# Layer 0's modulation blocks by four column groups of TensorE's array, their four partial rows added by one matmul; x loaded ahead of the last two blocks

## The chip, the cores and the metric

The kernel runs as one program on one core of a Trainium2 chip. Its engines are TensorE (PE, with its weight loads apart as PEld), VectorE (DVE), ScalarE (ACT), GpSimd (POOL) and SyncE (SP), which here only issues DMAs. The metric is the device time of one execution in microseconds, as the median of several runs. Before the change it is 2294.83 us (3 runs, 2293.36 to 2297.54).

## What is computed

Two layers of a diffusion backbone over 256 latent and 256 context tokens of width 1024. All of it is in fp32. Each layer is a mixer and a mixture of experts, and each of the two is preceded by a norm whose result is shifted and scaled, and followed by a gated add. Shift, scale and gate come from one vector per stream, `c` for the latent tokens and `c_ctx` for the context:

```python
cs = jax.nn.silu(c)            # (1, 1024)
ccs = jax.nn.silu(c_ctx)       # (1024,)
for l in range(2):
    ml = (cs @ w_mod[l] + b_mod[l])[:, None, :]      # w_mod[l]: 1024 x 6144
    mc = ccs @ w_mod[l] + b_mod[l]
    sh1, sc1, g1, sh2, sc2, g2 = jnp.split(ml, 6, axis=-1)
    csh1, csc1, cg1, csh2, csc2, cg2 = jnp.split(mc, 6, axis=-1)
    hl = modulate(rms_norm(x, g_mix[l]), sh1, sc1)
    hc = modulate(rms_norm(ctx, g_mix[l]), csh1, csc1)
    ...                                              # mixer, gated add, norm, experts, gated add
```

The change concerns `ml` and `mc` of layer 0 alone: two rows of 1024 numbers times a matrix of 1024 x 6144, 25 MB that are read once and nothing can start without.

## The kernel before

The program is a row of stages, and in each stage every engine has its own list of instructions, written out by hand; semaphores order the engines against each other. At a stage's end `end_stage` makes four engines (all but SP) wait for each other. The first stage, mod0, is the modulation of layer 0.

**The loop over blocks.** `w_mod` is cut into 12 blocks of 512 columns, 2 MB each. A block lies in one of two slots of `stream` ([128, 2, 8, 512]): partition p holds rows 8p to 8p+7 of the matrix. For block n = 2i + j (slot j) the engines do this:

- SP (`load_block`, L447 to L450) waits on `stream_free` until the slot's last block has been used, then issues one DMA of 2 MB, in pieces of 2 KB.
- PE (L1066 to L1071) waits for the landing (`stream_ld0` or `stream_ld1`), then runs `product`: 8 matmuls, one for each k, that accumulate in bank B[j]. The weights held in the array are `csT[:, k, :]`, 128 x 2 (SiLU of c and c_ctx), and the block's 512 columns move through. The last one frees the slot. One such fp32 matmul stands in the trace as two, each with its weight load.
- ACT (L837 to L844) copies the two rows of the bank into `mod_stage`, issues a DMA that stores them in `mod_dram`, and waits until the store has landed before it goes on.

**Around the loop.** SP's list is: c and c_ctx, blocks 0 and 1, the table of constants `con`, 17 small loads, the router's two, blocks 2 to 11, then x and ctx into `X`, then `mod_cols` (shift and scale, read back from `mod_dram` a column per partition, in two halves that wait for 4 and for 10 stored blocks), then the first two blocks of the next projection's weights (each waits for its slot), then the gate rows. After its last block ACT waits for the small loads and for X, computes the squares of the norm (L804, four tiles), and the stage ends. The next stage, norm1, needs `rstd` from GpSimd, scales and turns the tiles on PE, and writes hT; then the projection (proj0) begins on PE.

Of the kernel before, what the change touches and what calls it, by code (L numbers as in the profile page):

```python
# [70 lines left out]
for _l in range(DEPTH):  # L71
# [5 lines left out]
CONSTS = ["ident", "swap", "cos", "sin", "tri_le", "tri_ge", "tri_lt", "ones", "mask_lo", "mask_hi",  # L77
          "iota", "rowid", "pcol"]
CWID = dict(cos=SEQ, sin=SEQ, rowid=NT * TOPK, pcol=1)

# [10 lines left out]
def const_table():  # L91

    at, n = const_columns()
    t = np.zeros((P, n), np.float32)

    def put(name, a):
        t[:, at[name][0]:at[name][1]] = a

    r = np.arange(P)
    put("ident", np.eye(P))  # L100
    put("swap", np.eye(P)[(r // 64) * 64 + (r % 64 + 32) % 64])
    half = 16
    inv = (np.float32(10000.0) ** (-np.arange(half, dtype=np.float32) / np.float32(half))).astype(np.float32)
    tok = np.arange(SEQ)
    row, col = (tok // GRID_W).astype(np.float32), (tok % GRID_W).astype(np.float32)
    ang = np.concatenate([row[:, None] * inv, col[:, None] * inv], axis=-1).astype(np.float32)
    put("cos", np.cos(ang).T[r % 32])
    put("sin", np.sin(ang).T[r % 32] * np.where(r % 64 < 32, -1.0, 1.0)[:, None])
    a, b = r[:, None], r[None, :]
    put("tri_le", a <= b)  # L110
    put("tri_ge", a >= b)
    put("tri_lt", a < b)
    put("ones", 1.0)
    put("mask_lo", np.where(b < a, NEG, 0.0))
    put("mask_hi", np.where(b > a, NEG, 0.0))
    put("iota", np.broadcast_to(b, (P, P)))
    k = np.arange(NT * TOPK)[None, :]
    put("rowid", ((k // TOPK) * P + a) * TOPK + k % TOPK + 1)
    put("pcol", a)
    return t  # L120

# [3 lines left out]
V_ROWS = 84  # L125
N_SMALL = 1 + 2 * DEPTH + 7 + 6


def build(nc, a, out):
    at, ncon = const_columns()  # L130
    ctx = ExitStack()
    with ctx:
# [20 lines left out]
        craw = sb("craw", [P, 2, KD])  # L153
        csT = sb("csT", [P, KD, 2])
        gvec = sb("gvec", [P, 2, DEPTH, KD])
# [38 lines left out]


        gate_rows = [G, G]
        gate_bias = [wd[:, 1], G[:, :, 1, :]]
# [248 lines left out]
        def _(sp):  # L446
# [66 lines left out]
            w_mod = a["w_mod"][0].rearrange("(p k) n -> p k n", k=KD)  # L513
            for j in range(2):
                load_block(j, j, w_mod[:, :, j * 512:j * 512 + 512])

# [3 lines left out]

            small_load(con[:], a["con"])
            for l in range(DEPTH):
# [14 lines left out]
            for l in range(DEPTH):  # L537
# [7 lines left out]
                if l == 0:  # L545
                    with sp.Fori(1, 6) as i:
                        for j in range(2):
                            load_block(i * 2 + j, j, w_mod[:, :, bass.ds(i * 1024 + j * 512, 512)])
                    sp.dma_start(X[:, 0:NL, :], a["x"][0].rearrange("(t p) d -> p t d", p=P)).then_inc(S("ld_x"), 16)
                    sp.dma_start(X[:, NL:NT, :], a["ctx"][0].rearrange("(t p) d -> p t d", p=P)).then_inc(S("ld_x"), 16)  # L550
                    for half in range(2):
                        load_mod(0, half)
# [88 lines left out]
        def _(pool):  # L641
# [7 lines left out]
            def add_gates(l, gis):  # L649
# [3 lines left out]
                for gi in gis:  # L653
                    for s in range(2 - l):
                        link(pool.tensor_tensor(G[:, gi, s, :], gate_rows[l][:, gi, s, :], gate_bias[l][:, gi, :], ALU.add), "gates_ready")

# [4 lines left out]

            link(pool.memset(half_exp[:], -0.5))
            for l in range(DEPTH):
                nt = NT if l == 0 else NL
# [133 lines left out]
        def _(act):  # L798
# [35 lines left out]
            act.wait_ge(S("ld_c"), 32)  # L834
            link(act.activation(csT[:].rearrange("p k s -> p s k"), craw[:], ACT.Silu), "c_silu")

            with act.Fori(0, 6) as i:  # L837
                for j in range(2):

                    act.wait_ge(S("stream_free"), i * 2 + (j + 3))  # L840
                    act.activation(mod_stage, B[j][0:2, :], ACT.Copy).then_inc(S("mod_moved"), 1)
                    act.wait_ge(S("mod_moved"), i * 2 + (j + 3))
                    act.dma_start(mod_dram[0, :, bass.ds(i * 1024 + j * 512, 512)], mod_stage).then_inc(S("mod_stored"), 16)
                    act.wait_ge(S("mod_stored"), i * 32 + (j * 16 + 16))  # L844
            act.wait_ge(S("ld_small"), 16 * N_SMALL)
# [180 lines left out]
        def _(pe):  # L1026
# [14 lines left out]
            def mod1(j):  # L1041
# [3 lines left out]
                pe.wait_ge(S("mod_moved"), 14 + j - 1)  # L1045
                product(mod1_bank(j)[0:2, :], [(csT[:, k, :], W[:, k, :]) for k in range(KD)]).then_inc(S("mod1_mm"), 1)
                pe.drain().then_inc(S("stream_free"), 1)
# [11 lines left out]
            pe.sem_inc(S("stream_free"), 2)  # L1059
            pe.wait_ge(S("c_silu"), 1)  # L1060
            for l in range(DEPTH):
                nt = NT if l == 0 else NL
                cat = catA if l == 0 else catC
                if l == 0:

                    with pe.Fori(0, 6) as i:  # L1066
                        for j in range(2):
                            pe.wait_ge(S(f"stream_ld{j}"), i * 16 + 16)

                            pe.wait_ge(S("mod_moved"), i * 2 + (j + 1))  # L1070
                            product(B[j][0:2, :], [(csT[:, k, :], stream[:, j, k, :]) for k in range(KD)]).then_inc(S("stream_free"), 1)  # L1071
                    pe.wait_ge(S("ld_small"), 16 * N_SMALL)
# [925 lines left out]
```

## Time and profile before

| what | us |
|---|---|
| median of 3 runs | 2294.83 |
| the profiled execution | 2298.84 |
| its span, first to last instruction | 2297.0 |
| PE busy | 2018.5 (88% of the span) |
| DVE, ACT, POOL busy | 650.7, 356.7, 300.4 |
| moved by DMA | 578.72 MB |

The span is cut into 40 slices of 57.4 us on the page; the first two hold the stage that is changed. PE's busy time counts what the engine had in flight, and a matmul's end is modelled, so a busy PE is not a fast one. `PEclk` or the granted clock is the share of full speed that the throttle granted: 1.00 is 2.4 GHz, 0.50 is 1.2 GHz. An engine with `q` behind its name (SPq, ACTq) stands for its sequencer, which issues DMAs.

### The profile page before, as it was taken

To read this page: it belongs to the slowest core of one execution; us is meant where nothing else is said; L and a number is where in the kernel's file an instruction comes from. 1 tells how busy PE (TensorE), PEld (TensorE's weight loads), DVE (VectorE), ACT (ScalarE), POOL (GpSimd) and SP (SyncE) were. 2 spreads that over 40 slices of the span, in tenths; PEclk is the share of its full clock that TensorE was granted. 3 is DMA by queue.
4 is the path that set the end of the run, shared out by engine and by line. 5 is a ranking of instruction groups with operands and counts; after the bars stand their busy time and mean duration, and the time that the engine had idled before them with its cause. 6 is when DMAs were issued, how large, how long until landed. Compare 5 with 4: busy or idle time off the path is not lost. (4 is left out here: it accounts for less than half of the span.)

```text
span 2297.0 us, 25308 instructions
## 1 busy us (share of the span) xinstructions
PE 2018.5 (88%) x8843; PEld 1232.5 (54%) x8843; DVE 650.7 (28%) x1251; ACT 356.7 (16%) x661; POOL 300.4 (13%) x433
## 2 busy tenths in 40 slices
PE   7879799986999999999976998666689999999995
PEld 1134246453666666666644443343466666666672
DVE  0010655147111111111145005564621111111114
ACT  0020632030111111111122001400101111111111
POOL 0020000001221111212101000030122122221210
PEclk9989997988999999999986998878789999999997
DMA  7831340125799999999956323201479999999984
GB/s 245 290 141 55 110 147 1 37 92 221 279 417 408 397 385 397 390 376 385 370 240 223 110 73 136 103 1 37 162 280 381 386 393 370 391 369 365 390 344 180
DMA packets 143277, 578.72 MB, mean 252 GB/s; under 512 B 31348, under 2 KB 36808, under 8 KB 91000
## 3 DMA queue, kind: packets, MB, share of 16 engines
q1 hardware_dynamic: 115480, 527.54, 58.6%
q0 software_dynamic: 27648, 50.39, 5.8%
q8 instruction: 31, 0.51, 0.1%
q14 instruction: 22, 0.18, 0.0%
q10 hardware_dynamic: 96, 0.10, 0.0%
HBM read 573.65 MB, written 54.62 MB: 274 GB/s over the span
## 5 line engine op out<-in xcount | busy, mean ns | idle before, releaser
L1034 PE MATMUL B<-con,R 128*128 128x128 f32 (+1 forms) x1235 | 205.9, 302 | 82.0 <-DVE R L1483 23.1
L1034 PEld LDWEIGHTS B<-con,R 128*128 128x128 f32 (+1 forms) x1235 | 177.5, 193 | 181.6 <-issue 128.4
L1030 PE MATMUL B<-wg,R 128*128 128x256 f32 x1024 | 247.7, 398 | 27.9 <-DMA wu<-in_w_e_up 25.0
L1923 DVE TENSOR_TENSOR R<-R,B 128x256 f32<-128x256 f32 x96 | 40.4, 421 | 680.8 <-ACT R L1002 680.8
L1030 PEld LDWEIGHTS B<-wg,R 128*128 128x128 f32 x1024 | 200.2, 201 | 59.1 <-issue 28.8
L1030 PE MATMUL B<-hT,stream 128*128 128x512 f32 (+1 forms) x592 | 227.5, 545 | 4.5 <-DVEq L326 3.2
L1030 PE MATMUL B<-wu,R 128*128 128x256 f32 x1024 | 231.5, 379 | 0.0
L1030 PE MATMUL B<-wd,R 128*128 128x512 f32 x512 | 230.5, 593 | 0.0
L1394 PE MATMUL B<-stream,R 128*64 128x256 f32 x2048 | 228.1, 381 | 0.0
L1030 PE MATMUL B<-stream,csT 128*2 128x512 f32 x384 | 177.2, 619 | 38.2 <-DMA stream<-in_w_mod 29.0
L760 POOL DMA_INDIRECT y_rows<-R,sca_i x96 | 97.7, 1018 | 851.6 <-DVE R L1917 839.6
L1030 PEld LDWEIGHTS B<-wu,R 128*128 128x128 f32 x1024 | 194.6, 190 | 26.5
L1394 PEld LDWEIGHTS B<-stream,R 128*64 128x64 f32 x2048 | 144.2, 137 | 73.2
L1030 PEld LDWEIGHTS B<-hT,stream 128*128 128x128 f32 x592 | 113.7, 194 | 114.8 <-issue 106.5
L1002 ACT ACTIVATE R<-B 128x256 f32<-128x256 f32 x96 | 36.9, 384 | 842.2 <-PE B L1030 575.2
L1917 DVE COPY R<-B 128x512 f32<-128x512 f32 x96 | 66.4, 692 | 275.6 <-PE B L1030 178.3
L1030 PEld LDWEIGHTS B<-wd,R 128*128 128x128 f32 x512 | 92.4, 190 | 92.6 <-issue 92.6
L1030 PEld LDWEIGHTS B<-stream,csT 128*2 128x2 f32 x384 | 31.9, 87 | 181.1 <-issue 163.1
L1420 PE MATMUL B<-hT,R 128*64 128x512 f32 x512 | 116.9, 599 | 1.8 <-DVE R L1929 1.8
L660 POOL TENSOR_TENSOR small<-small,half_exp 128x4 f32<-128x4 f32 (+1 forms) x9 | 7.9, 882 | 837.0 <-DVE small L1482 837.0
L1492 DVE COPY R<-B 128x512 f32<-128x512 f32 (+2 forms) x75 | 47.3, 631 | 243.4 <-PE B L1030 225.8
L743 POOL DMA_INDIRECT R<-h_rows,gat_i x96 | 100.0, 1041 | 83.2 <-POOL gat_i L740 82.1
(211 smaller groups left out, 1651.5 us busy)
## 6 DMA issues: line engine op xcount, KB each, us to landing
wg<-in_w_e_gate SPq DMA_DIRECT2D x64, 1024.0 KB, 10.3
wu<-in_w_e_up SPq DMA_DIRECT2D x64, 1024.0 KB, 19.8
wd<-in_w_e_down SPq DMA_DIRECT2D x64, 1024.0 KB, 21.7
stream<-in_w_e_gate SPq DMA_DIRECT2D x64, 1024.0 KB, 11.1
stream<-in_w_e_up SPq DMA_DIRECT2D x64, 1024.0 KB, 20.4
hT<-in_w_e_down SPq DMA_DIRECT2D x64, 1024.0 KB, 15.6
stream<-in_w_mod SPq DMA_DIRECT2D x24, 2048.0 KB, 8.7
R<-y_rows SPq DMA_DIRECT2D x24, 1024.0 KB, 7.8
```

Of the source, the lines that this page charges most:

```text
L660: pool.tensor_tensor(rstd[:, 0:n], ss[:, 0:n], half_exp[:, 0:n], ALU.pow).then_inc(S("rstd"), 1)
L743: pool.indirect_dma_start(out=xg[:, slot, :], out_offset=None, in_=h_rows, in_offset=bass.IndirectOffsetOnAxis(gat_i[:, slot:slot + 1], 0) ...
L760: pool.indirect_dma_start(out=y_rows, out_offset=bass.IndirectOffsetOnAxis(sca_i[:, slot:slot + 1], 0), in_=ysb[:, slot, :], in_offset=Non ...
L1002: act.activation(sg[:, slot, :], B[2 + slot][:, 0:DE], ACT.Silu).then_inc(S("sg_ready"), 1)
L1030: ins = pe.matmul(out, lhsT, rhs, start=(start and n == 0), stop=(n == len(pairs) - 1))
L1034: return pe.transpose(out, in_, C["ident"][0:n, 0:n])
L1394: ins = pe.matmul(B[2 + slot][64 * h:64 * h + 64, c0:c0 + DE], xgT[:, slot, k * P + 64 * h:k * P + 64 * h + 64], w[2 + h][:, k, :], start= ...
L1420: ins = pe.matmul(B[6 + h][64 * m:64 * m + 64, :], actT[:, slot, j * P + 64 * m:j * P + 64 * m + 64], w_down[2 + m][:, j, cols], start=(j ...
L1492: link(dve.tensor_copy(dst, x), name)
L1917: dve.tensor_copy(ysb[:, slot, 512:1024], B[7][:, :]).then_inc(S("y_dve"), 1)
L1923: dve.tensor_tensor(act_[:, slot, :], sg[:, slot, :], B[2 + slot][:, DE:2 * DE], ALU.mult).then_inc(S("act_ready"), 1)
```

## The change

**PE.** `csT` becomes 32 columns wide, of which 30 are zero. The 8 matmuls of a block are written in two rounds of four; matmul g of a round puts its result on partitions 32g to 32g+31 of the bank, so that it uses the 32 columns of the array that belong to them. After the second round the bank holds four partial pairs of rows, which have to be added. The slot is freed here. ACT copies the whole bank to `mod_parts` (a part of hT that nothing uses yet), and a further matmul with the constant `fold` (128 x 2, ones where the partition is 0 or 1 modulo 32) adds them into bank B[2+j].

**ACT.** Per block one more copy (128 x 512), then the copy of two rows as before. The wait for a store stands ahead of the next copy into `mod_stage` instead of behind the store. The first pair of blocks is written out ahead of the loop.

**SP.** `con` is loaded between blocks 0 and 1, and PE waits for it before its first block. x and ctx are loaded ahead of blocks 10 and 11.

```diff
-CWID = dict(cos=SEQ, sin=SEQ, rowid=NT * TOPK, pcol=1)
+CWID = dict(cos=SEQ, sin=SEQ, rowid=NT * TOPK, pcol=1, fold=2)
...
+    put("fold", a % 32 == np.arange(2)[None, :])
...
-        csT = sb("csT", [P, KD, 2])
+        csT = sb("csT", [P, KD, 32])
...
+        mod_parts = hT[:, 0:2, :]
...
-            for j in range(2):
-                load_block(j, j, w_mod[:, :, j * 512:j * 512 + 512])
+            load_block(0, 0, w_mod[:, :, 0:512])
+            sp.dma_start(con[:], a["con"]).then_inc(S("ld_con"), 16)
+            load_block(1, 1, w_mod[:, :, 512:1024])
...
-            small_load(con[:], a["con"])
...
-                    with sp.Fori(1, 6) as i:
+                    with sp.Fori(1, 5) as i:
                         for j in range(2):
                             load_block(i * 2 + j, j, w_mod[:, :, bass.ds(i * 1024 + j * 512, 512)])
                     sp.dma_start(X[:, 0:NL, :], a["x"][0].rearrange("(t p) d -> p t d", p=P)).then_inc(S("ld_x"), 16)
                     sp.dma_start(X[:, NL:NT, :], a["ctx"][0].rearrange("(t p) d -> p t d", p=P)).then_inc(S("ld_x"), 16)
+                    for j in range(2):
+                        load_block(10 + j, j, w_mod[:, :, 5120 + j * 512:5632 + j * 512])
...
+            link(pool.memset(csT[:], 0.0))
...
-            link(act.activation(csT[:].rearrange("p k s -> p s k"), craw[:], ACT.Silu), "c_silu")
-            with act.Fori(0, 6) as i:
+            act.wait_ge(S("pool_chain"), 2)
+            link(act.activation(csT[:, :, 0:2].rearrange("p k s -> p s k"), craw[:], ACT.Silu), "c_silu")
+            def mod0_pair(i):
                 for j in range(2):
                     act.wait_ge(S("stream_free"), i * 2 + (j + 3))
-                    act.activation(mod_stage, B[j][0:2, :], ACT.Copy).then_inc(S("mod_moved"), 1)
+                    act.activation(mod_parts[:, j, :], B[j][:, :], ACT.Copy).then_inc(S("mod_staged"), 1)
+                    act.wait_ge(S("mod_folded"), i * 2 + (j + 1))
+                    wait(act, "mod_stored", i * 32 + j * 16)
+                    act.activation(mod_stage, B[2 + j][0:2, :], ACT.Copy).then_inc(S("mod_moved"), 1)
                     act.wait_ge(S("mod_moved"), i * 2 + (j + 3))
-                    act.dma_start(mod_dram[0, :, bass.ds(i * 1024 + j * 512, 512)], mod_stage).then_inc(S("mod_stored"), 16)
-                    act.wait_ge(S("mod_stored"), i * 32 + (j * 16 + 16))
...
+                    act.dma_start(mod_dram[0, :, col], mod_stage).then_inc(S("mod_stored"), 16)
+            mod0_pair(0)
+            with act.Fori(1, 6) as i:
+                mod0_pair(i)
...
             pe.wait_ge(S("c_silu"), 1)
+            pe.wait_ge(S("ld_con"), 16)
...
                             pe.wait_ge(S(f"stream_ld{j}"), i * 16 + 16)
+                            for h in range(2):
+                                for g in range(4):
+                                    ins = pe.matmul(B[j][32 * g:32 * g + 32, :], csT[:, 4 * h + g, :], stream[:, j, 4 * h + g, :],
+                                                    start=(h == 0), stop=(h == 1))
+                            ins.then_inc(S("stream_free"), 1)
+                            pe.wait_ge(S("mod_staged"), i * 2 + (j + 1))
                             pe.wait_ge(S("mod_moved"), i * 2 + (j + 1))
-                            product(B[j][0:2, :], [(csT[:, k, :], stream[:, j, k, :]) for k in range(KD)]).then_inc(S("stream_free"), 1)
+                            pe.matmul(B[2 + j][0:2, :], C["fold"], mod_parts[:, j, :], start=True, stop=True).then_inc(S("mod_folded"), 1)
```

The four sums of the gate rows on GpSimd now count on GpSimd's own semaphore instead of `gates_ready`, on which nothing waited; layer 1's blocks take `csT[:, k, 0:2]`.

On PE, the loop over the blocks of mod0 and the first matmul behind it, before (a row is one instruction or `x8` of them, with its result and the result's size; `ISA` and `REGISTER_ALU` are waits and the loop's counting):

```order
L1030 MATMUL B<-stream,csT 2x512 [waits mod_moved]
L1030 MATMUL B<-stream,csT 2x512 x7
L1070 REGISTER_ALU [waits stream_ld1]
L1030 MATMUL B<-stream,csT 2x512 [waits mod_moved]
L1030 MATMUL B<-stream,csT 2x512 x7
L1066 REGISTER_ALU
L1066 COMPARE_AND_BRANCH
L1034 MATMUL B<-con,R 128x84 [waits ld_small]
```

and with the change:

```order
L1089 MATMUL B<-stream,csT 32x512 [waits stream_ld0]
L1089 MATMUL B<-stream,csT 32x512 x7
L1092 ISA
L1095 MATMUL B<-hT,con 2x512 [waits mod_moved,mod_staged]
L1089 MATMUL B<-stream,csT 32x512 [waits stream_ld1]
L1089 MATMUL B<-stream,csT 32x512 x7
L1092 REGISTER_ALU
L1095 MATMUL B<-hT,con 2x512 [waits mod_moved,mod_staged]
L1083 REGISTER_ALU
L1083 COMPARE_AND_BRANCH
L1050 MATMUL B<-con,R 128x84 [waits ld_small]
```

Behind the 8 matmuls of each block stands a ninth (its input `hT` is `mod_parts`, its weights `con` are `fold`), which waits for ACT's copy; the next block's matmuls are queued behind it.

On SP, the DMAs from the loop over the blocks to the gate rows, before:

```order
L450 DMA stream<-in_w_mod 128x8x512
L546 REGISTER_ALU
L546 COMPARE_AND_BRANCH
L549 DMA X<-in_x 128x2x1024
L550 DMA X<-in_ctx 128x2x1024
L498 DMA mod_cols<-mod_dram 128x2x8 [waits mod_stored]
L498 DMA mod_cols<-mod_dram 128x2x8
L500 DMA mod_cols_bias<-in_b_mod 128x2x8
L498 DMA mod_cols<-mod_dram 128x2x8 [waits mod_stored]
L498 DMA mod_cols<-mod_dram 128x2x8
L500 DMA mod_cols_bias<-in_b_mod 128x2x8
L450 DMA stream<-in_ab_w_in 128x8x512 [waits stream_free] x2
```

and with the change:

```order
L452 DMA stream<-in_w_mod 128x8x512
L548 REGISTER_ALU
L548 COMPARE_AND_BRANCH
L551 DMA X<-in_x 128x2x1024
L552 DMA X<-in_ctx 128x2x1024
L452 DMA stream<-in_w_mod 128x8x512 [waits stream_free] x2
L500 DMA mod_cols<-mod_dram 128x2x8 [waits mod_stored]
L500 DMA mod_cols<-mod_dram 128x2x8
L502 DMA mod_cols_bias<-in_b_mod 128x2x8
L500 DMA mod_cols<-mod_dram 128x2x8 [waits mod_stored]
L500 DMA mod_cols<-mod_dram 128x2x8
L502 DMA mod_cols_bias<-in_b_mod 128x2x8
```

The two loads of X stand behind block 9 now, and blocks 10 and 11 behind them; what follows has kept its order.

## Rows read from the trace of the kernel before

**Rows 1.** Page, part 2: PE's busy tenths and GB/s in 40 slices.

```profile
PE   7879799986999999999976998666689999999995
GB/s 245 290 141 55 110 147 1 37 92 221 279 417 408 397 385 397 390 376 385 370 240 223 110 73 136 103 1 37 162 280 381 386 393 370 391 369 365 390 344 180
```

**Rows 2.** Timeline of PE, 0 to 140 us: start, length, what [idle before <- releaser].

```profile
10.86 15.21 PE L1030 MATMUL B<-stream,csT 128*2 128x512 f32 x32 [10.86 <-DMA stream<-in_w_mod]
29.59 15.59 PE L1030 MATMUL B<-stream,csT 128*2 128x512 f32 x32 [3.52 <-DMA stream<-in_w_mod]
...
96.64 7.03 PE L1030 MATMUL B<-stream,csT 128*2 128x512 f32 x16 [1.92 <-DMA stream<-in_w_mod]
105.73 8.69 PE L1030 MATMUL B<-stream,csT 128*2 128x512 f32 x16 [2.06 <-DMA stream<-in_w_mod]
...
135.61 4.56 PE L1030 MATMUL B<-hT,stream 128*128 128x512 f32 x10 [1.60 <-DVEq L326]
```

**Rows 3.** Waits, 0 to 130 us: who for whom: total us, times, longest.

```profile
ACT mod_stage L841 <- PE B L1030: 105.0, 12, 16.2
...
PE B L1030 <- DMA stream<-in_w_mod: 24.5, 7, 10.9
```

**Rows 4.** Busy time by stretch: PE, PEld, DVE, ACT, POOL; clock, DMA share, GB/s.

```profile
3.30:9.40 6.10, 0.00 (x0) 0.00 (x0) 0.00 (x0) 0.00 (x0) 0.00 (x0) 1.00 0.98 337
9.40:14.80 5.40, 3.94 (x7) 0.70 (x8) 0.00 (x0) 0.00 (x0) 0.00 (x0) 1.00 1.05 395
...
17.00:21.50 4.50, 4.50 (x12) 0.85 (x10) 0.00 (x0) 0.59 (x1) 0.00 (x0) 1.00 0.84 157
...
67.00:70.00 3.00, 3.00 (x8) 0.59 (x7) 0.00 (x0) 0.00 (x0) 0.00 (x0) 1.00 1.04 388
```

**Rows 5.** DMAs by line L450: their time from issue to landing.

```profile
DMA to landing us min/median/max: 8.5/8.9/15.0
```

**Rows 6.** Timeline of PE in the expert stage: full width, then two column groups.

```profile
610.09 3.60 PE L1030 MATMUL B<-wd,R 128*128 128x512 f32 x8
...
621.64 3.65 PE L1420 MATMUL B<-hT,R 128*64 128x512 f32 x16
```

**Rows 7.** Timeline of ACT, 92 to 125 us.

```profile
103.70 0.59 ACT L841 ACTIVATE mod_stage<-B 2x512 f32<-2x512 f32 x1 [8.36 <-PE B L1030]
104.45 0.24 ACTq L843 DMA_DIRECT2D mod_dram<-mod_stage  x1
...
115.20 0.24 ACTq L843 DMA_DIRECT2D mod_dram<-mod_stage  x1
119.10 1.06 ACT L804 ACTIVATE R<-X 128x1024 f32<-128x1024 f32 x1 [4.06 <-DMA mod_dram<-mod_stage]
...
123.61 0.19 ACT L804 ACTIVATION_READ_ACCUMULATOR R<-X 128x1 f32 x1
```

**Rows 8.** Groups of ACT by form: a copy of a whole bank.

```profile
L868 ACT ACTIVATE R<-B 128x512 f32<-128x512 f32 x7 | 4.2, 597 | 88.2 <-PE B L1030 88.2
```

**Rows 9.** Timeline of SP: the last small load, and block 2.

```profile
17.22 0.43 SPq L544 DMA_DIRECT2D router_b<-in_b_router  x1
19.38 0.58 SPq L450 DMA_DIRECT2D stream<-in_w_mod  x1
```

**Rows 10.** DMA issues, 0 to 130 us: KB each, median us to landing.

```profile
con<-in_con SPq DMA_DIRECT2D x1, 848.5 KB
mod_cols<-mod_dram SPq DMA_DIRECT2D x4, 8.0 KB, 10.2
```

**Rows 11.** As rows 4: the end of mod0, then PE in bursts.

```profile
114.40:119.10 4.70, 0.24 (x2) 0.09 (x1) 2.04 (x11) 0.59 (x1) 0.00 (x0) 1.00 0.84 284
...
245.00:255.00 10.00, 5.92 (x12) 2.03 (x12) 8.79 (x14) 0.67 (x1) 0.00 (x0) 1.00 0.60 210
1198.70:1208.30 9.60, 8.27 (x16) 4.70 (x16) 9.25 (x11) 0.00 (x0) 0.00 (x0) 0.51 1.02 422
1208.60:1211.10 2.50, 1.13 (x4) 0.68 (x4) 2.39 (x4) 0.00 (x0) 0.00 (x0) 1.00 1.01 419
```

More of the change, by code:

```diff
@@ L77 @@
 CONSTS = ["ident", "swap", "cos", "sin", "tri_le", "tri_ge", "tri_lt", "ones", "mask_lo", "mask_hi",
-          "iota", "rowid", "pcol"]
-CWID = dict(cos=SEQ, sin=SEQ, rowid=NT * TOPK, pcol=1)
+          "iota", "rowid", "pcol", "fold"]
+CWID = dict(cos=SEQ, sin=SEQ, rowid=NT * TOPK, pcol=1, fold=2)
 def const_columns():
@@ L125 @@
 V_ROWS = 84
-N_SMALL = 1 + 2 * DEPTH + 7 + 6
+N_SMALL = 2 * DEPTH + 7 + 6
 def build(nc, a, out):
@@ L654, in add_gates @@
                     for s in range(2 - l):
-                        link(pool.tensor_tensor(G[:, gi, s, :], gate_rows[l][:, gi, s, :], gate_bias[l][:, gi, :], ALU.add), "gates_ready")
+                        link(pool.tensor_tensor(G[:, gi, s, :], gate_rows[l][:, gi, s, :], gate_bias[l][:, gi, :], ALU.add))
             def rsqrt(q, n=4):
@@ L834, in _ @@
             act.wait_ge(S("ld_c"), 32)
-            link(act.activation(csT[:].rearrange("p k s -> p s k"), craw[:], ACT.Silu), "c_silu")
-            with act.Fori(0, 6) as i:
+            act.wait_ge(S("pool_chain"), 2)
+            link(act.activation(csT[:, :, 0:2].rearrange("p k s -> p s k"), craw[:], ACT.Silu), "c_silu")
+            def mod0_pair(i):
                 for j in range(2):
                     act.wait_ge(S("stream_free"), i * 2 + (j + 3))
-                    act.activation(mod_stage, B[j][0:2, :], ACT.Copy).then_inc(S("mod_moved"), 1)
+                    act.activation(mod_parts[:, j, :], B[j][:, :], ACT.Copy).then_inc(S("mod_staged"), 1)
+                    act.wait_ge(S("mod_folded"), i * 2 + (j + 1))
+                    wait(act, "mod_stored", i * 32 + j * 16)
+                    act.activation(mod_stage, B[2 + j][0:2, :], ACT.Copy).then_inc(S("mod_moved"), 1)
                     act.wait_ge(S("mod_moved"), i * 2 + (j + 3))
-                    act.dma_start(mod_dram[0, :, bass.ds(i * 1024 + j * 512, 512)], mod_stage).then_inc(S("mod_stored"), 16)
-                    act.wait_ge(S("mod_stored"), i * 32 + (j * 16 + 16))
+                    if isinstance(i, int):
+                        col = slice(i * 1024 + j * 512, i * 1024 + j * 512 + 512)
+                    else:
+                        col = bass.ds(i * 1024 + j * 512, 512)
+                    act.dma_start(mod_dram[0, :, col], mod_stage).then_inc(S("mod_stored"), 16)
+            mod0_pair(0)
+            with act.Fori(1, 6) as i:
+                mod0_pair(i)
             act.wait_ge(S("ld_small"), 16 * N_SMALL)
@@ L1045, in mod1 @@
                 pe.wait_ge(S("mod_moved"), 14 + j - 1)
-                product(mod1_bank(j)[0:2, :], [(csT[:, k, :], W[:, k, :]) for k in range(KD)]).then_inc(S("mod1_mm"), 1)
+                product(mod1_bank(j)[0:2, :], [(csT[:, k, 0:2], W[:, k, :]) for k in range(KD)]).then_inc(S("mod1_mm"), 1)
                 pe.drain().then_inc(S("stream_free"), 1)
```

## Prediction

> **What bounds the kernel now.** I read the page's slices first. PE is busy in nearly all of them, and the first two, which hold mod0, show PE at seven and eight tenths and DMA at 245 and 290 GB/s where later slices reach 417 [rows 1]. So neither is at its limit there: they wait for each other. The timeline of PE shows how. Blocks 0 to 11 run from 10.86 to 114.42 us (105.73 + 8.69), 8.63 us a block; after each pair PE waits 2 to 3.5 us for a load [rows 2]. The waits say the same in total: ACT waits 105.0 us for PE, PE 24.5 us for loads [rows 3]. A block's 16 traced matmuls take 7.03 us at full clock [rows 2], its load 5.4 us of pure transfer (2.097 MB at the 388 GB/s of a steady stretch [rows 4]), and 8.9 us from issue to landing [rows 5]. The two slots can't cover 7.03 + 8.9 us: per pair 15.9. No other engine does anything then, and nothing can start before mod0 ends, so what is saved here should go through to the end.
>
> **The change, part by part.** The sum is made on one point, the first matmul of the projection: 135.61 us [rows 2]. From ACT's first square at 119.10 [rows 7] to there lie 16.5 us that the change leaves alone.
>
> *The main matmuls.* The number of traced matmuls stays 16 a block; what changes is how many run at once. The expert stage has the nearest thing: 16 matmuls of 512 columns in two groups of 64 array columns take 3.65 us, 8 of full width 3.60 [rows 6]. So two groups run side by side with no loss: eight steps of 0.43 plus 0.2 at the end. Four groups aren't in the trace. From one side they could do no better than two: 3.65 us; from the other four steps: 4 x 0.43 + 0.2 = 1.94 us. At worst nothing overlaps and it stays 7.03. I take 1.94 (3.65 at half clock), because the nearest row lost nothing to its second group.
> The Trainium skill, page "TensorE: Matmul & The Clock Gate", section "Measured speedup vs the span model", has 2.38 times for three column tiles and 3.07 for four row tiles. At 3.07 the estimate for the main part is 2.3 us, and the sum hardly moves, since a block's load is longer.
>
> *Copy and fold.* ACT's copy of the bank costs 0.60 [rows 8]; the two rows cost 0.59 [rows 7], so width is all that counts, and that is equal. Then two traced matmuls for the fold, 0.86 until PE is free (1.72 at half clock), with 0.15 for the semaphores on the way (PE's block ends at 103.67, ACT starts at 103.70 [rows 2, 7]). PE's chain a block: 1.94 + 0.75 + 0.86 = 3.55 at full clock, 3.65 + 0.75 + 1.72 = 6.12 at half. The copy and fold stand behind the freeing of the slot, so they lie beside the next load while PE's chain stays under 5.4; at half clock that cover is gone and they cost 0.7 a block. Queued behind the fold's wait is the next block's main part alone.
>
> *The loads.* A slot's round is 8.9 from issue to landing plus the main part, for two slots (8.9 + 1.94)/2 = 5.42 a block at full clock, the same as the transfer itself, and 6.27 at half. So a block costs 5.4 to 6.3, against 8.63.
>
> *The clock.* PE would be busy some 2.8 of each 5.4 us, in bursts. The nearest rows: bursts keep full clock between 245 and 255 us (5.92 of 10 us busy, granted 1.00); in layer 0's combine, PE is busy 8.27 of 9.60 us at 0.51, where a burst there gets 1.00, PE is busy only 1.13 of 2.50 us [rows 11]. Before, too, blocks behind a wait of 2.06 us took 8.69 instead of 7.03 [rows 2]. So I expect it to go up and down: 5.75 a block.
> The same page of the Trainium skill, section "HAM oscillation — how this bites in real kernels", says that bursts shorter than the wait for the next DMA start cold each time. It speaks against this change, and the combine rows agree with it; it is the first rival.
>
> *The start.* Data of block 0 is in by 9.4 us, PE starts 1.46 later [rows 2, 4]. con is 0.87 MB [rows 10], 2.2 us at 395 GB/s, now ahead of block 1: in by 11.6, PE starts at 13.0 instead of 10.86. That is a loss of 2.2 us which nothing feels: SP issues its small loads until 17.65 [rows 9] and can't load block 2 before, and their data fills 17.0 to 21.5 at 157 GB/s [rows 4]. Block 2 lands at about 28.5 (21.5 + 5.4 + 1.4, and a little), where PE met it at 29.59 before. Bounds: 28.3 and 29.6.
>
> *Blocks 3 to 11 and X.* Seven blocks (3 to 9) at 5.75 are 40.3. X is 2.1 MB too, 5.4 us, and has to pass ahead of blocks 10 and 11; PE starves meanwhile, and the three transfers follow without a gap: 16.2. Block 11 is in at 28.5 + 40.3 + 16.2 = 85.0, where PE met it at 105.73. X ahead costs 5.4 us here; in return it isn't awaited afterwards.
>
> *The end.* Main 2.8 (between 1.94 and 3.65), copy and semaphores 0.75, fold 1.3 to its result, two-row copy and DMA issue 1.0: 5.9. The wait for the last store, 119.10 - 115.44 = 3.7 us [rows 7], is gone from here, since it only stands ahead of the next copy; in the loop a store of 3.7 has more than 5 us. Squares start at 90.9, the projection at 90.9 + 16.5 = 107.4: 28.2 us earlier.
>
> *What I cost at nothing.* The shift and scale columns: their second half waits for ten stores, which I put at 78.4, and lands about 10.2 us after that [rows 10], by 89; VectorE's work of 2.0 us at this place [rows 11] ends near 92, the squares, which last 4.7 us [rows 7], at 95.6. If they came 5 us later, they would be the end of the stage. The projection's first block waits for slot 0, free at about 82, and lands behind block 11, far ahead of 107. The clearing of csT lies ahead of con's landing.
>
> The profiled execution took 2298.84 us, 1.84 of it outside the span of 2297.0; the median of the runs is 4.0 lower. 2298.84 - 28.2 - 4.0 = 2266.6, so 2267 us. Gapless at full clock it would be: block 11 in at 28.5 + 10 x 5.4 = 82.5, end part 4.8, projection at 103.8: 31.8 saved, 2263. I put the forecast's own range at 2258 to 2273, with a few us for the clock elsewhere.
>
> **Rivals.**
> 1. *Half clock throughout.* Seven blocks at 6.2, then 16.2, then 7.1 for the end: 28.5 + 43.4 + 16.2 + 7.1 + 16.5 = 111.7, 23.9 saved: 2271. For it: combine's rows. Against: at half clock PE is nearly without a gap, which brought the clock back within a block before (8.69 and not 14). By the rule of the skill's page above it would be this one.
> 2. *Two groups at a time,* should PE's order of issue not let more overlap. Main 3.65, a slot's round (8.9 + 3.65)/2 = 6.3 at full clock; at half 7.1 + 0.75 + 1.72 = 9.6. At 7 a block, for 10 and 11 too as far as X leaves it: 28.5 + 49 + 17 + 7 + 16.5 = 118: 17.6 saved, 2277. For it: rows 6 show no more than two. Against: no sign there of a limit.
> 3. *No overlap for 32 columns.* The change then doesn't do what it says. PE's chain is 7.03 + 0.75 + 0.86 = 8.6, 12 blocks from 13.0 end at 117, squares at about 119, as before: 2295, no change.
> 4. *No overlap and half clock in a third of the blocks.* Four of twelve at 14 + 0.75 + 1.72 = 16.4 add 31: 2326, slower. It decides from a chain of 8.6 a block, that is, a main part over 7.0. For it: gaps behind each copy, and combine's 0.51 at 86% busy. Against: rows 6.
> 5. *The columns or another small load come late behind the blocks,* now that the queue is never empty: 10 to 15 us saved, 2282. For it: 10.2 us to landing already.
>
> **Chances.** Forecast 0.52; half clock 0.18; two at a time 0.12; late small loads 0.07; no overlap 0.05, and with half clock 0.06. The first four are faster by more than 0.2% (4.6 us, about what a measurement of this kernel can tell from no change): 0.88 or 0.89. The range that leaves out no more than two in ten runs from 2258, below the gapless case, to 2279, which takes in two at a time.
>
> **What would show it.** In the profile of the changed kernel, the main matmuls of a block should start in fours 0.43 us apart (two at a time, or one, is rival 2 or 3); the stretch from 30 to 80 us should move about 360 to 388 GB/s, where before it had gaps; granted clock between 0.5 and 1; block 11's first matmul near 85 us, the first square near 91, the projection's first matmul near 107, and behind that the same lengths as before. I am wrong if blocks follow each other at over 7 us, if the squares wait for something other than the last copy, or if the gain at 107 is given back later.

## The result, and the profile after

The changed kernel takes 2281.75 us (median of 5 runs, 2275.79 to 2286.09) against 2294.03 for the kernel before, run beside it (5 runs, 2290.47 to 2297.54): a ratio of 0.9945, 95% interval 0.9925 to 0.9966. It is faster by 12.3 us, well under half of the 28 us forecast, and lies above the range's upper end of 2279. The profiled execution took 2280.89 us.

Page of the kernel after, parts 1 and 2: busy time of the engines, PE's tenths and GB/s in 40 slices.

```profile
PE 1972.3 (87%) x8867; PEld 1219.7 (54%) x8867; DVE 651.2 (29%) x1251; ACT 364.0 (16%) x673; POOL 300.4 (13%) x434
...
PE   4599799996999999999966998666789999999995
...
GB/s 301 334 46 116 124 75 1 74 75 235 352 414 405 385 400 380 396 376 397 348 273 181 74 109 145 61 1 37 209 273 384 384 399 371 379 373 365 389 337 182
```

PE is busy for 46.2 us less than before (2018.5), and the time fell by 12.3: most of the time by which PE is less busy it now waits. The first two slices go from seven and eight tenths to four and five, and DMA from 245 and 290 GB/s to 301 and 334, short of the 388 at which the forecast's loads were to run [rows 1, 4].

Timeline of PE in the kernel after, 0 to 140 us (columns as in [rows 2]; L1089 is a block's main part, L1095 its fold, L1046 the projection).

```profile
14.27 3.64 PE L1089 MATMUL B<-stream,csT 128*32 128x512 f32 x16 [14.27 <-DMA con<-in_con]
...
29.82 3.64 PE L1089 MATMUL B<-stream,csT 128*32 128x512 f32 x16 [6.64 <-DMA stream<-in_w_mod]
...
42.35 3.62 PE L1089 MATMUL B<-stream,csT 128*32 128x512 f32 x16 [1.29 <-DMA stream<-in_w_mod]
46.67 1.02 PE L1095 MATMUL B<-hT,con 128*2 128x512 f32 x2 [0.70 <-ACT hT L847]
48.55 1.92 PE L1089 MATMUL B<-stream,csT 128*32 128x512 f32 x16 [0.87 <-DMA stream<-in_w_mod]
...
61.48 1.93 PE L1089 MATMUL B<-stream,csT 128*32 128x512 f32 x16 [1.49 <-DMA stream<-in_w_mod]
...
68.03 3.64 PE L1089 MATMUL B<-stream,csT 128*32 128x512 f32 x16 [2.90 <-DMA stream<-in_w_mod]
...
74.50 2.92 PE L1089 MATMUL B<-stream,csT 128*32 128x512 f32 x16 [0.24 <-DMA stream<-in_w_mod]
...
85.07 3.64 PE L1089 MATMUL B<-stream,csT 128*32 128x512 f32 x16 [5.90 <-DMA stream<-in_w_mod]
89.43 1.86 PE L1095 MATMUL B<-hT,con 128*2 128x512 f32 x2 [0.72 <-ACT hT L847]
90.37 3.86 PE L1089 MATMUL B<-stream,csT 128*32 128x512 f32 x16
...
114.03 4.56 PE L1046 MATMUL B<-hT,stream 128*128 128x512 f32 x10 [1.66 <-DVEq L328]
```

These answer to [rows 2]. A block's 16 traced matmuls take 1.92 us at full clock and 3.64 at half, where it was 7.03: the four groups run side by side. In the block at 48.55 four of them begin within 0.03 us and the following fours 0.43 to 0.46 us apart, as the forecast's sign had it. Block 2 starts at 29.82, block 8 at 68.03, so a block now takes 6.37 us (38.21 / 6). From 29.82 on each block shown but block 11 waits for a load. The projection starts at 114.03, 21.6 earlier than in the trace of before, and not 28.2.

PE's wait for loads in the kernel after, 0 to 118 us; then the landing of the loads issued between 30 and 66 us; then the stretch 42 to 68 us (columns as in [rows 4]).

```profile
PE B L1089 <- DMA stream<-in_w_mod: 22.2, 8, 6.6
```

```profile
DMA to landing us min/median/max: 8.7/9.5/10.9
```

```profile
42.00:68.00 26.00, 14.74 (x72) 2.20 (x72) 0.00 (x0) 4.77 (x9) 0.00 (x0) 0.84 0.97 342
```

A load lands 9.5 us after its issue, where the working of the forecast had 8.9 [rows 5], and the queue moves 342 GB/s with a DMA share of 0.97. At that rate 2.097 MB take 6.13 us, and not 5.4. From 30 to 80 us it is 342 GB/s as well, below the 360 to 388 that the forecast named as its sign.

### The profile page after: what moved, and what is told of

It is laid out like the page before. It is cut to its first block and busy times, and to the rows that moved or that the text cites. A ratio compares the mean times of both kernels' runs of the same rounds, so it can differ in the third digit from the quotient of the medians.

```text
span 2279.0 us, 25377 instructions
## 1 busy us (share of the span) xinstructions
PE 1972.3 (87%) x8867; PEld 1219.7 (54%) x8867; DVE 651.2 (29%) x1251; ACT 364.0 (16%) x673; POOL 300.4 (13%) x434
## 5 line engine op out<-in xcount | busy, mean ns | idle before, releaser
L1046 PE MATMUL B<-wg,R 128*128 128x256 f32 x1024 | 236.9, 385 | 36.4 <-DMA wu<-in_w_e_up 33.9
L1046 PE MATMUL B<-hT,stream 128*128 128x512 f32 (+1 forms) x592 | 227.4, 544 | 4.8 <-DVEq L328 3.5
L1046 PE MATMUL B<-wu,R 128*128 128x256 f32 x1024 | 231.5, 379 | 0.0
L1046 PE MATMUL B<-wd,R 128*128 128x512 f32 x512 | 230.5, 593 | 0.0
L1046 PEld LDWEIGHTS B<-wg,R 128*128 128x128 f32 x1024 | 192.3, 193 | 64.8 <-issue 38.1
L1046 PEld LDWEIGHTS B<-wu,R 128*128 128x128 f32 x1024 | 194.6, 190 | 26.5
L1046 PEld LDWEIGHTS B<-hT,stream 128*128 128x128 f32 x592 | 113.6, 194 | 115.0 <-issue 106.5
L1046 PEld LDWEIGHTS B<-wd,R 128*128 128x128 f32 x512 | 92.5, 191 | 92.6 <-issue 92.6
L1046 PE MATMUL B<-stream,csT 128*2 128x512 f32 x192 | 89.2, 619 | 13.6 <-DVE R L1503 6.5
L1046 PE MATMUL B<-stream,R 128*128 128x512 f32 x192 | 87.3, 616 | 1.9 <-POOLq L328 0.9
## 6 DMA issues: line engine op xcount, KB each, us to landing
stream<-in_w_e_gate SPq DMA_DIRECT2D x64, 1024.0 KB, 10.8
```

The costliest lines, as they stand in the source:

```text
L1046: ins = pe.matmul(out, lhsT, rhs, start=(start and n == 0), stop=(n == len(pairs) - 1))
```

## The experiments

All are run beside the kernel before, and ratios are to it. "The stage" is the time from the span's start to the first matmul of the projection.

**1. The two kernels once more (b_again, a_again).** No edit.

> The kernel before, once more, to see how much its first stage differs from one execution to the next. The trace of before had three blocks that began at half clock (8.69 us where a block at full clock takes 7.03), and that execution lay 4.8 us above the median of the runs. Theory A: the half-clock blocks are chance, and this trace begins the projection some 3 to 5 us earlier than 135.6, near 131 to 133; then the change saves less in the first stage than one pair of traces shows. Theory B: they belong to the kernel, the projection begins at 135 to 136 again, and the missing time lies behind the first stage. Time against before: 0.

> The changed kernel once more. Its first trace began the projection at 114.0 us. If the clock there is chance, this one lies between 109 and 116 with another pattern of half-clock blocks; if half clock belongs to the short bursts, it is 113 to 115 again, with seven or more of the twelve blocks at half clock for some part. Time: 12 to 14 us under before.

Before: 2293.74 us, 1.0004 (0.9995 to 1.0013). After: 2279.2, 0.9945 (0.9932 to 0.9958). So the 0.55% stands. But the stage of the kernel before is shorter in this trace: timeline of PE, kernel before, second trace.

```profile
29.24 14.07 PE L1030 MATMUL B<-stream,csT 128*2 128x512 f32 x32 [1.96 <-DMA stream<-in_w_mod]
45.36 13.89 PE L1030 MATMUL B<-stream,csT 128*2 128x512 f32 x32 [2.05 <-DMA stream<-in_w_mod]
61.25 14.14 PE L1030 MATMUL B<-stream,csT 128*2 128x512 f32 x32 [2.00 <-DMA stream<-in_w_mod]
...
131.61 10.57 PE L1030 MATMUL B<-hT,stream 128*128 128x512 f32 x24 [1.61 <-DVEq L326]
```

Three pairs follow each other at 16.0 us with main parts of 14 us at or near full clock; in the trace that the forecast used, the main parts of pairs took 15.21 and 15.59 [rows 2], blocks behind a wait being partly at half clock. The projection starts at 131.61 here and at 135.61 there. So the half clock in the first trace of before was in part a slow draw, as theory A has it. After's second trace begins the projection at 112.93, with eight of its twelve blocks partly at half clock.

**2. What the overlap of the groups is worth (one_group).** All eight matmuls in one column group; fold, waits and order of loads as in the change. The copy takes the 32 rows that hold a result (the rest of `mod_parts` is set to zero once, which is not shown here).

```diff
-    for h in range(2):
-        for g in range(4):
-            ins = pe.matmul(B[j][32 * g:32 * g + 32, :], csT[:, 4 * h + g, :], stream[:, j, 4 * h + g, :],
-                            start=(h == 0), stop=(h == 1))
+    for k in range(KD):
+        ins = pe.matmul(B[j][0:32, :], csT[:, k, :], stream[:, j, k, :], start=(k == 0), stop=(k == KD - 1))
...
-    act.activation(mod_parts[:, j, :], B[j][:, :], ACT.Copy).then_inc(S("mod_staged"), 1)
+    act.activation(mod_parts[0:32, j, :], B[j][0:32, :], ACT.Copy).then_inc(S("mod_staged"), 1)
```

> The changed kernel with all eight matmuls of a block in the first column group, one after another; copy (32 rows), fold, the order of the loads and all waits stay. It prices the overlap of the groups by itself. PE's chain is then 7.03 + 0.75 + 0.86 = 8.6 us a block at full clock; projection at 131 to 137, time within 4 us of the kernel before. If the gain came from elsewhere (the order of X, the store's wait), it would stay near 114 and 14 us under before.

2303.08 us, 1.0049 (1.0034 to 1.0065): slower, and by more than the 4 us expected. Timeline of PE in this kernel:

```profile
33.25 7.03 PE L1089 MATMUL B<-stream,csT 128*32 128x512 f32 x16
...
41.81 7.03 PE L1089 MATMUL B<-stream,csT 128*32 128x512 f32 x16
...
140.12 2.41 PE L1047 MATMUL B<-hT,stream 128*128 128x512 f32 x5 [1.34 <-DVEq L328]
```

From block 1 to block 8 PE goes on without a wait for loads at 8.56 us a block, as rival 3's chain of 8.6 had it. Between this and the changed kernel lie 26 us of the stage (140.12 - 114.03): the overlap is real, and without it copy, fold, the later start and X ahead cost some 11 us (0.49% of 2293). The projection was expected at 131 to 137 here; two waits for loads, at blocks 9 and 10 (0.75 and 2.07 us), and block 0, which took 9.59 us and not 7.03, were not in that sum.

**3. Is it the clock (warm)?** Filler matmuls of 256 columns on a free bank, ahead of the first block, before each fold and behind it, so that PE has no long gap.

```diff
+    fill(18)
     pe.wait_ge(S("ld_con"), 16)
...
     ins.then_inc(S("stream_free"), 1)
+    fill(1)
...
     pe.matmul(B[2 + j][0:2, :], C["fold"], ...)
+    fill(4)
```

> The changed kernel with matmuls of no use on PE (32 x 256 columns, 0.43 us at full clock): 18 ahead of block 0, one between a block's main part and its fold, four behind the fold, so that PE's pauses shrink to under 1 us. Theory A (half clock makes a slot's round 8.9 + 3.6 us long, so 6.3 us a block): blocks 3 to 9 mostly at full clock, 5.4 to 5.6 us apart instead of 6.4, block 9 begins at 69 to 70 us instead of 74.5, projection near 109, 4 to 6 us earlier than without them. Rival (the loads themselves take 6.3 us a block in this pattern, whatever the clock): clock 1.0, but blocks still 6.2 to 6.5 us apart and projection at 113 to 115. If the added matmuls run at half clock they cost 4.3 us a block, and the stage is longer.

2282.52 us, 0.9953 (0.9941 to 0.9965): no better than the change. Its timeline of PE, then the stretch 42 to 68 us, then the landing of the loads issued between 30 and 66 us:

```profile
43.45 1.92 PE L1095 MATMUL B<-stream,csT 128*32 128x512 f32 x16 [0.36 <-DMA stream<-in_w_mod]
...
55.42 1.93 PE L1095 MATMUL B<-stream,csT 128*32 128x512 f32 x16 [0.41 <-DMA stream<-in_w_mod]
...
68.29 1.92 PE L1095 MATMUL B<-stream,csT 128*32 128x512 f32 x16 [0.66 <-DMA stream<-in_w_mod]
```

```profile
42.00:68.00 26.00, 21.42 (x118) 6.75 (x115) 0.00 (x0) 4.80 (x9) 0.00 (x0) 1.00 0.96 346
```

```profile
DMA to landing us min/median/max: 8.8/10.1/12.9
```

The first and the last of these are blocks 4 and 8. The granted clock is 1.00, each of the five main parts takes 1.92 or 1.93, and the blocks are still 6.21 us apart (24.84 / 4). What PE no longer needs, the loads take more: 10.1 us to landing. So the rival of this run held, and the clock is not what separates 6.4 from 5.4.

**4. Is it the two slots (slots4)?** Blocks go to four slots; the two new ones are the expert buffers `wg` and `wu`, which nothing uses yet. X stays ahead of blocks 10 and 11. The loops over the blocks are written out, and slots 2 and 3 borrow two semaphores (neither is shown here).

```diff
+    mod0_slots = [stream[:, 0], stream[:, 1]] + [... for w in (wg, wu)]
...
+    def load_mod0(n):
+        if n >= 4:
+            sp.wait_ge(S("stream_free"), n - 1)
+        sp.dma_start(mod0_slots[n % 4], w_mod[:, :, n * 512:n * 512 + 512]).then_inc(S(mod0_ld[n % 4]), 16)
```

> The changed kernel with four slots for the blocks of layer 0 instead of two (wg and wu, which nothing uses yet, are slots 2 and 3), its loops written out; order and matmuls stay. The loads then never wait for PE. Theory A (two slots are too few: a slot's round of landing, main part and new load is 12.3 us for two blocks): blocks 4 to 9 follow at 5.4 us, the pace of 388 GB/s, block 2 begins near 23 us, block 11 at 76 to 79 instead of 90.4, projection at 99 to 102, the kernel 24 to 27 us under before. Theory B (in a queue that is never empty the last of the 16 DMA engines lags, and a block has landed only when all have): blocks still 6.0 to 6.3 us apart, block 11 near 84 to 87, projection near 107 to 110, 18 to 21 us under before.

2271.94 us, 0.991 (0.9897 to 0.9924). Timeline of PE, then the stretch 45 to 67 us, then the landing of the loads issued between 30 and 66 us:

```profile
45.24 1.92 PE L1097 MATMUL B<-stream,csT 128*32 128x512 f32 x16 [1.58 <-DMA stream<-in_w_mod]
...
50.65 1.92 PE L1097 MATMUL B<-wg,csT 128*32 128x512 f32 x16 [1.75 <-DMA wg<-in_w_mod]
...
56.08 3.58 PE L1097 MATMUL B<-wu,csT 128*32 128x512 f32 x16 [1.77 <-DMA wu<-in_w_mod]
...
61.50 1.92 PE L1097 MATMUL B<-stream,csT 128*32 128x512 f32 x16
...
66.89 1.92 PE L1097 MATMUL B<-stream,csT 128*32 128x512 f32 x16 [1.73 <-DMA stream<-in_w_mod]
...
82.89 4.10 PE L1097 MATMUL B<-wu,csT 128*32 128x512 f32 x16
...
106.26 4.13 PE L1053 MATMUL B<-hT,stream 128*128 128x512 f32 x9 [1.51 <-DVEq L331]
```

```profile
45.00:67.00 22.00, 13.54 (x76) 2.30 (x80) 0.00 (x0) 4.74 (x8) 0.00 (x0) 0.92 1.05 391
```

```profile
DMA to landing us min/median/max: 18.5/20.3/23.1
```

The blocks are 5.41 us apart (21.65 / 4), also where one at half clock stands between (56.08), and the queue moves 391 GB/s. A single load lands 20.3 us after its issue, since it stands behind others, and nobody feels it. So the 0.8 to 1.0 us a block above the transfer are the price of two slots, and not of TensorE.

Where two slots lose the rate can be read in stretches of the trace, first of the kernel after, then of slots4:

```profile
46.50:48.50 2.00, 1.02 (x2) 0.09 (x2) 0.00 (x0) 0.70 (x2) 0.00 (x0) 1.00 0.60 184
53.00:55.00 2.00, 0.00 (x0) 0.00 (x0) 0.00 (x0) 0.46 (x1) 0.00 (x0) 1.00 0.84 254
74.00:80.00 6.00, 4.20 (x19) 0.68 (x18) 0.00 (x0) 1.77 (x3) 0.00 (x0) 0.79 1.03 406
```

```profile
47.00:49.00 2.00, 1.18 (x6) 0.09 (x2) 0.00 (x0) 0.66 (x2) 0.00 (x0) 1.00 1.05 388
53.00:55.00 2.00, 1.02 (x2) 0.09 (x2) 0.00 (x0) 0.82 (x2) 0.00 (x0) 1.00 1.05 389
```

In the kernel after, block 6's load is issued at 46.15, when block 4's main part has freed the slot, and block 5's load is by then near its end (it lands at 48.51): for two us the queue moves 184 GB/s. The next dip, at 53 to 55 us, comes although block 7's load has been issued at 50.68, 2.3 us before. With four slots there is no dip at either place, the loads being issued some 20 us before they land. And where X stands in the queue beside the blocks (74 to 80 us), the kernel with two slots moves 406 GB/s, too. So what counts is how many loads stand in the queue ahead of need; why a load issued 2.3 us before does not yet close the gap is not shown.

The pace is theory A's, the whole is not: the projection begins at 106.26 for 99 to 102, and the kernel is 20.8 us under before for 24 to 27. Block 4 starts at 38.28 only, 9.7 us behind block 3, since SP issues its load at 28.25, behind all small loads.

**5. X ahead of the last blocks.** By itself in the kernel before (x_ahead_alone); undone in the change (x_late); and undone with four slots, where con goes behind block 1 and PE waits for it only at the first fold (slots4_xlate).

```diff
# x_late, in the changed kernel (x_ahead_alone is the reverse, in the kernel before)
-    sp.dma_start(X[:, 0:NL, :], ...)
-    sp.dma_start(X[:, NL:NT, :], ...)
     for j in range(2):
         load_block(10 + j, j, ...)
+    sp.dma_start(X[:, 0:NL, :], ...)
+    sp.dma_start(X[:, NL:NT, :], ...)
```

> The kernel before with one part of the change: x and ctx ahead of blocks 10 and 11. If X's transfer fits into the gaps that the loads leave there (some 2 to 3 us a block), the projection begins 0 to 2 us later; if it takes its own 5.4 us from the blocks, 4 to 6 us later than 131.6 to 135.6. Block 11 no longer shares the queue with X (it landed 10.5 us behind its issue instead of 8.7), which gives up to 2 us back. Expected: 0 to 4 us slower than before.

> The changed kernel with x and ctx loaded behind blocks 10 and 11, as in the kernel before; the column groups and the fold stay. Theory A (loads end the stage: X ahead costs its own 5.4 us of transfer): block 11 begins 5 to 6 us earlier, at about 85 us, the squares then wait for X for 0 to 2 us, the projection begins 4 to 5.5 us earlier, at 109, and the kernel takes 17 us less than before. Rival (PE at half clock, and not the queue, sets the pace; or the squares wait for X in its place): projection within 1.5 us of 114, no gain.

> Four slots as in slots4, x and ctx behind block 11 again, and the constants behind block 1, with PE waiting for them ahead of the first fold only. X's own transfer leaves the way to block 11: 5.4 to 6.2 us earlier there than in slots4, if the queue is the bound; the squares may then wait for X, which lands 6 us or more behind block 11, against 7.7 us from block 11's first matmul to the squares. Expected: projection 4 to 6 us ahead of slots4. If X is shared out among the blocks loaded beside it and only delays them, 0 to 3 us.

Alone it costs: 2296.5 us, 1.0017 (1.0008 to 1.0026), 4 us, the upper end of what was expected. Undone in the change: 2275.83, 0.993 (0.9918 to 0.9943), an interval that overlaps that of the change (0.9932 to 0.9958). Timeline of SP and then of PE in that kernel:

```profile
74.15 6.75 SPq L452 DMA_DIRECT2D stream<-in_w_mod  x2
80.94 0.66 SPq L553 DMA_DIRECT2D X<-in_x  x1
```

```profile
83.25 1.92 PE L1089 MATMUL B<-stream,csT 128*32 128x512 f32 x16 [1.23 <-DMA stream<-in_w_mod]
...
91.32 3.41 PE L1089 MATMUL B<-stream,csT 128*32 128x512 f32 x16 [4.41 <-DMA stream<-in_w_mod]
...
114.20 27.73 PE L1046 MATMUL B<-hT,stream 128*128 128x512 f32 x64 [1.60 <-DVEq L328]
```

Its stage is as long as after's (114.20), as the rival had it, while its time is 17.7 us under before, as theory A had it. X is issued at 80.94, directly behind the load of block 11, so the two lie in the queue together, and block 11 comes 8.07 us after block 10. In this trace blocks 2 to 8 are 6.53 apart (30.57 to 69.72), too. So in the changed kernel with its two slots the place of X gives no verdict.

With four slots the kernel takes 2266.0 us, 0.9889 (0.9874 to 0.9904), 5.9 less than slots4; the two intervals touch (slots4's begins at 0.9897), so the size is rough. Timeline of PE and then of ACT in slots4_xlate:

```profile
67.35 1.92 PE L1097 MATMUL B<-stream,csT 128*32 128x512 f32 x16 [1.78 <-DMA stream<-in_w_mod]
...
72.75 1.92 PE L1097 MATMUL B<-wg,csT 128*32 128x512 f32 x16 [1.74 <-DMA wg<-in_w_mod]
...
78.18 1.92 PE L1097 MATMUL B<-wu,csT 128*32 128x512 f32 x16 [1.77 <-DMA wu<-in_w_mod]
...
100.02 10.57 PE L1054 MATMUL B<-hT,stream 128*128 128x512 f32 x24 [1.61 <-DVEq L331]
```

```profile
83.67 1.06 ACT L818 ACTIVATE R<-X 128x1024 f32<-128x1024 f32 x1 [1.09 <-DMA X<-in_ctx]
```

X now lands while PE and ACT finish block 11, and ACT waits 1.09 us for it, in place of a transfer of 5.4 ahead of the blocks. The stage ends 6.2 us earlier (106.26 - 100.02). con's move gives none of that in these traces: block 9 starts at 66.89 in slots4 and at 67.35 here. X's place gives 5.2 (from block 9 to block 11 it is 16.00 us there and 10.83 here), and most of the rest is block 11's main part, 4.10 us there and 1.92 here. This is the best version that was run; it beats both kernels.

**6. Is something given back behind the stage (b3, b4, a3, a4)?** No edit: two more traces of each kernel, one execution each.

> A third trace of the kernel before. The first two began the projection at 135.6 and 131.6 us, and from there to the end took 2162 and 2159 us. If the first trace was a slow draw in the first stage, this one begins it near 131, with one or two blocks at half clock after block 0; behind it 2159 to 2163.

> A fourth trace of the kernel before, for the same question: projection at 130 to 136 us, 2159 to 2163 us behind it.

> A third trace of the changed kernel. The first two began the projection at 114.0 and 112.9 us and took 2166 and 2162 us behind it; the times lie 12 to 14 us under before, the beginnings 17 to 22. Theory A (what is missing lies in chance draws of the clock, here and in the traces of before): 112 to 117 us, and 2160 to 2166 behind. Theory B (the change costs the later stages a steady 3 us or more): 113 to 114, and 2164 to 2167 behind, against 2159 to 2163 before.

> A fourth trace of the changed kernel, for the same question: by theory A 112 to 117 us and 2160 to 2166 behind, by theory B 113 to 114 and 2164 to 2167.

| trace | span | projection starts | what is left |
|---|---|---|---|
| before, first | 2297.0 | 135.61 | 2161.4 |
| b_again | 2290.4 | 131.61 | 2158.8 |
| b3 | 2289.5 | 129.84 | 2159.7 |
| b4 | 2294.2 | 132.36 | 2161.8 |
| after, first | 2279.0 | 114.03 | 2165.0 |
| a_again | 2274.4 | 112.93 | 2161.5 |
| a3 | 2277.8 | 115.79 | 2162.0 |
| a4 | 2278.9 | 115.74 | 2163.2 |

The last column is the span less the start. The stage: 132.4 on average before (129.8 to 135.6), 114.6 after (112.9 to 115.8): 17.7 saved. Behind it: 2160.4 against 2162.9, with 3.0 to 3.5 us of spread among the traces of one kernel, and the other kernels with four groups lie from 2157.5 (x_late) to 2163.7 (warm). About half of the 2.5 us lies in one place, the 64 matmuls of layer 0's router: they take 11.6 to 11.9 us in three traces of before and 13.5 in b4, and 13.2 to 13.7 in all four of after. The granted clock differs there (0.61 in b3, 0.52 in after's first trace), and not the work: of the other kernels with column groups, warm, slots4 and slots4_xlate have the same matmuls in 11.7 to 11.9 us, x_late in 12.9. So 2.5 us may be given back or may be chance; eight traces do not settle it.

## Why the prediction was wrong

The direction and the place were right, the size was not. By its own steps, against after's first trace, where a block's place is its first matmul:

| step | forecast | trace | difference |
|---|---|---|---|
| block 2 in | 28.5 | 29.82 | +1.3 |
| blocks 3 to 9 | 40.3 | 44.68 | +4.4 |
| X, 10 and 11 | 16.2 | 15.87 | -0.3 |
| end, to the squares | 5.9 | 7.70 | +1.8 |
| squares to projection | 16.5 | 15.96 | -0.5 |
| projection | 107.4 | 114.03 | +6.6 |

To the 6.6 us in the stage come the 4.0 of the offset (below) and 3.6 behind the stage (2165.0 against 2161.4 in the trace that was used), where the forecast had the same lengths as before. The three add up to 14.2, and 2266.6 + 14.2 is 2280.8, the time of this execution (2280.89).

- **Main part, copy and fold: right.** 1.92 and 3.64 us for 1.94 and 3.65; ACT's copy 0.60; the two traced fold matmuls 1.02, for 0.86. Rivals 2 to 4 fell with the main part, and one_group shows what rival 3 would have cost. The Trainium skill ("TensorE: Matmul & The Clock Gate", section "Measured speedup vs the span model") has 3.07 times for four row tiles, and the estimate of 2.3 us from it was too high for these four column groups: 7.03 to 1.92 is 3.66 times.
- **The loads: the step that failed.** The term is 5.75 us a block; it measured 6.37. The forecast read 8.9 us from issue to landing [rows 5] as if it were the load's own and took it over into a slot's round. In the first trace of before the loads issued from 38.5 to 88.0 us are 6.9 to 10.8 us apart, so that each had the queue almost to itself, and landed after 8.5 to 8.7 us; in that of after those issued from 33.7 to 63.6 us are 4.5 to 7.3 apart, the loads of the two slots lie beside each other for longer, and they land after 8.7 to 10.9. The landing time is then an outcome of the change: medians of 9.4 to 9.8 us in after's four traces for the loads issued between 30 and 66 us, 10.1 in warm. Slot 0's rounds in after's four traces give 6.2 to 6.4 us a block (block 2 to block 8). The forecast also took 5.42 as reachable since it equals the transfer; with two slots no kernel held it, even at clock 1.00 (6.21), and with four slots it came at once (5.41). X and blocks 10 and 11 came out right (15.87 for 16.2), and there the queue had more than two loads in it.
- **The clock: seen, but not what bound.** It goes up and down as expected (0.84 between 42 and 68 us; blocks of 3.62 and of 1.92 us). The blocks at 42.35 and 68.03 start at half clock, behind waits of 1.29 and 2.90 us, those at 48.55 and 61.48, behind 0.87 and 1.49, do not. The rule of the Trainium skill ("TensorE: Matmul & The Clock Gate", section "HAM oscillation — how this bites in real kernels") speaks of bursts shorter than the wait for the next DMA. The trace agrees in part only, as a wait of 1.29 us was followed by a cold start and one of 1.49 us was not. The combine rows, which the prediction took for agreement [rows 11], do not show the rule: PE is busy there for 8.27 of 9.60 us, so the bursts are longer than the waits. Rival 1 put the price of half clock throughout at 6.2 a block; the number is near what was measured, its cause is not, since warm took the half clock away and kept the 6.2.
- **The start.** PE waits for con, which stands behind block 0 in the queue, until 14.27, for 13.0 forecast. The forecast had block 0's data in by 9.4, read from the rates; in the trace of before that load lands at 10.73. Block 2 came 1.3 late, 0.2 outside the forecast's bounds.
- **The end** took 7.70, for 5.9: block 11's main part 3.86 for 2.8, and a wait of 1.91 for a store where 1.3 for the fold was forecast. The timeline of ACT in the kernel after:

```profile
52.88 0.59 ACT L850 ACTIVATE mod_stage<-B 2x512 f32<-2x512 f32 x1 [1.73 <-DMA mod_dram<-mod_stage]
...
91.41 0.59 ACT L850 ACTIVATE mod_stage<-B 2x512 f32<-2x512 f32 x1 [2.04 <-PE B L1095]
92.15 0.24 ACTq L856 DMA_DIRECT2D mod_dram<-mod_stage  x1
94.32 0.60 ACT L847 ACTIVATE hT<-B 128x512 f32<-128x512 f32 x1 [2.32 <-PE B L1089]
...
96.83 0.59 ACT L850 ACTIVATE mod_stage<-B 2x512 f32<-2x512 f32 x1 [1.91 <-DMA mod_dram<-mod_stage]
...
98.07 1.06 ACT L809 ACTIVATE R<-X 128x1024 f32<-128x1024 f32 x1 [0.65 <-ACT mod_stage L850]
```

  Blocks 10 and 11 come 5.3 us apart; block 10's store is issued at 92.15, and block 11's copy of two rows waits until 96.83 for its landing. Block 10 ran at half clock throughout, main and fold, but that is not the whole cause: the wait is in all four traces of after (1.91 to 3.45 us). The forecast had said that a store of 3.7 us has more than 5 us in the loop. It hasn't: ahead of five of the twelve copies of two rows ACT waits for a store, 1.2 to 1.9 us. In the loop no row of PE shows a wait for it; here it is the last wait before the squares. (In the forecast's gapless case the end part of 4.8 should be 5.0 by its own terms, which changes nothing else.)
- **The offset: the second step that failed.** 4.0 us were taken off because the profiled execution was that much above the median, as if they lay anywhere. Most of them lay in the very stage that the change shortens: four traces of before have the projection at 132.4 on average, and the one that was used at 135.6. Taking the saving against 135.6 and then taking off the 4.0 as well counts some 3.2 us twice. Against the averages the stage saves 17.7 us, of which the medians of the two comparisons show 12.3 and 14.3; what lies between is the 2.5 us behind the stage, chance, or both.
- **What was costed at nothing.** It held for the columns: the squares wait for the last copy, and not for a column or a small load (rival 5 fell). X ahead of the last blocks was priced at 5.4, in return for which it isn't awaited afterwards. But the kernel before didn't wait for it either: X had landed by 110.7 there, and the squares at 119.10 waited for the last store [rows 7]. x_ahead_alone shows a net cost of 4 us, and slots4_xlate a better place for it. That the rest keeps its length was a term at nothing, too, and is the open one (2.5 us on average).

## What to carry to other kernels

A time from issue to landing, read where loads come one by one, is not a constant of the load: when a change makes the consumer faster, reckon by the rate of the queue, and ask whether enough loads are in flight to hold it; two slots held 342 GB/s here, four 391. Read the rate and not only the share of busy time: in the two dips above the rate falls to 184 and 254 of 388 GB/s, the DMA share only to 0.60 and 0.84 of 1.05. When an engine gets three times faster and the time moves little, more buffers are the first thing to try. And read the stage that is to be changed in more than one trace, or at least correct for a slow draw there, before a saving is counted from it.

## What the runs showed of the hardware

- Four column groups of 32 run side by side in fp32 without loss: 16 traced matmuls in 1.92 us (four steps of 0.43 and 0.2 at the end), against 7.03 in one group in the same form (one_group).
- With two loads of 2 MB in flight at most, DMA's share is 0.97 and 342 GB/s are moved; with up to four it is 1.05 and 391. With two, the rate falls to 184 and 254 GB/s for two us where one load follows the other. That the 16 completions of a load come apart is not the cause: for blocks 2 to 8 they lie 1.2 to 2.7 us apart in after's trace, and 3.0 to 3.1 us for blocks 5 to 8 in that of slots4, at the full rate.
- With four slots a block at half clock cost nothing: 5.42 us to the next block, as between the others.
